# All nine embedding tiles computed in the routing stage, none behind the experts

## The edit

The number of tiles computed in the routing, `EB`, goes from 6 to 9, so none is left behind the experts, and the second copy of the embedding weights and inputs is no longer loaded. The number of result buffers, `KEPT`, goes from 5 to 4; each has a semaphore for its stores, and is written again when its last store has landed. The input is loaded in three transfers instead of two. The closing reads all nine tiles back from the DRAM tensor, and since its order begins with tile `EB % 9`, it now runs in the order 0 to 8 instead of 6, 7, 8, 0 to 5.

```diff
--- before.py
+++ after.py
@@ -1652,7 +1652,7 @@
         LATE = KD * D + D
         late = room("late_weights", LATE, es)
         wpg, gfB = late.take(KD, D), late.take(D)
-        EB, KEPT = 6, 5
+        EB, KEPT = NT + 1, 4
         late.at = 0
         wpp, pin = late.take(KE, D), late.take(EB, PLE)
         pTs, ppo = [late.take(KE, P) for _ in range(2)], [late.take(D) for _ in range(KEPT)]
@@ -1893,8 +1893,7 @@
         inputs_end = room("embedding_at_end", GU, es)
         wpgH = room("weights_high_at_end", 2 * GU, es, F32R).take(KD, D)
         wpgL = whole.take(KD, D)
-        wpp2, pin2 = inputs_end.take(KE, D), inputs_end.take(NT + 1 - EB, PLE)
-        pTs2 = [inputs_end.take(KE, P) for _ in range(2)]
+
         hf = [xg[3], xg[2]] + [wd[1][:, k] for k in range(2)]
         first = [wgu[0].rearrange("p i k n -> p (i k n)")[:, n * D:(n + 1) * D] for n in range(4)]
         y0, y1 = first[0:2], first[2:4]
@@ -1921,7 +1920,7 @@
             def _(sp):
                 w_gate = I["w_ple_gate"][0].rearrange("(p k) n -> p k n", k=KD)
                 sp.dma_start(rc, I["cst"][:, C_END:]).then_inc(S("rc"), 16)
-                sp.wait_ge(S("p_in"), 32)
+                sp.wait_ge(S("p_in"), 48)
                 for u in range(U):
                     load_gate_up(sp, u, u)
                     if u < 2:
@@ -1931,8 +1930,8 @@
                     for u in range(U):
                         next_gate_up(sp, slot(n, u), sp.snap(n * U + u), 4 * U * n + 4 * u - 12)
                         next_down(sp, slot(n, u - 2), sp.snap(n * U + u - 2))
-                    sp.wait_ge(S("pp_first"), 16)
-                    sp.wait_ge(S("pp_out"), 16 * (EB - 1))
+                    for i in range(KEPT):
+                        sp.wait_ge(S(f"pp_out{i}"), 16 * ((EB + KEPT - 1 - i) // KEPT))
                     settle(sp)
                     sp.dma_start(wpg[:, bass.ds(sp.snap(n - 1), 1)], w_gate[:, bass.ds(sp.snap(n - 1), 1)]).then_inc(S("wpg"), 16)
 
@@ -1944,9 +1943,7 @@
                 next_down(sp, slot(NE // U, -2), NE - 2)
                 sp.dma_start(wpg[:, KD - 1], w_gate[:, KD - 1]).then_inc(S("wpg"), 16)
                 sp.wait_ge(S("wL"), 4 * (NE - 2))
-                sp.dma_start(wpp2, I["w_ple_proj"][0].rearrange("(k p) n -> p k n", p=P)).then_inc(S("p_late"), 16)
-                sp.dma_start(pin2[:, 0:NT - EB], I["p_prompt"][0, 0, EB * P:].rearrange("(t p) n -> p t n", p=P)).then_inc(S("p_late"), 16)
-                sp.dma_start(pin2[0:DEC, NT - EB], I["p_sample"][0, :, 0, :]).then_inc(S("p_late"), 16)
+
                 sp.dma_start(gfB, I["norm_final"].partition_broadcast(P)).then_inc(S("gf"), 16)
                 next_down(sp, slot(NE // U, -1), NE - 1)
                 next_down(sp, slot(NE // U, 0), more)
@@ -1982,19 +1979,21 @@
 
                 def load_embedding(t):
                     R, rows = closing(t)
-                    sp.wait_ge(S("pg"), t - 2)
+                    if t >= 3:
+                        sp.wait_ge(S("pg"), t - 2)
                     sp.dma_start(pp[t % 3][0:R], pp_d[rows, :]).then_inc(S(f"pp{t % 3}"), 16)
 
                 sp.wait_ge(S("scattered"), 1)
                 load_outputs(0)
                 load_outputs(1)
+                for t in range(2):
+                    load_embedding(t)
                 for t in range(2, NTT):
                     if t >= 4:
                         sp.wait_ge(S("h3"), t - 3)
                         load_rows(t)
                     load_outputs(t)
-                    if t >= NTT - EB:
-                        load_embedding(t)
+                    load_embedding(t)
 
             @block.gpsimd
             def _(g):
@@ -2061,7 +2060,7 @@
                 def turn_embedding(t, R):
                     if t:
                         pe.wait_ge(S("pT"), t)
-                    src = pin[0:R, t] if t < EB else pin2[0:R, t - EB]
+                    src = pin[0:R, t]
                     for k in range(KE):
                         mm = nc.tensor.transpose(bank(3)[:, k * P:k * P + R], src[:, k * P:(k + 1) * P], ident[0:R, 0:R])
                     mm.then_inc(S("pT_ps"), 1)
@@ -2070,7 +2069,7 @@
                     pe.wait_ge(S("pT"), t + 1)
                     if t >= 2:
                         pe.wait_ge(S("pp_kept"), t - 1)
-                    x, w = (pTs[t % 2], wpp) if t < EB else (pTs2[t % 2], wpp2)
+                    x, w = pTs[t % 2], wpp
                     for m in range(2):
                         for k in range(KE):
                             mm = nc.tensor.matmul(bank(4 + 2 * (t % 2) + m)[0:R], x[:, k, 0:R], w[:, k, m * 512:(m + 1) * 512], start=(k == 0), stop=(k == KE - 1))
@@ -2082,7 +2081,7 @@
                             turn_embedding(t + 1, P if t + 1 < NT else DEC)
                         embedding(t, P if t < NT else DEC)
 
-                pe.wait_ge(S("p_in"), 32)
+                pe.wait_ge(S("p_in"), 48)
                 turn_embedding(0, P)
 
                 pe.wait_ge(S("mask"), 1)
@@ -2136,10 +2135,7 @@
 
                 overflow(pe, count, alone)
 
-                pe.wait_ge(S("p_late"), 48)
-                turn_embedding(EB, P)
                 pe.wait_ge(S("blocks_out"), 1)
-                embeddings(EB, NTT, NTT)
 
                 def turn(t):
                     pe.wait_ge(S("h2"), t + 1)
@@ -2343,10 +2339,7 @@
 
                 def gated(t):
                     v.wait_ge(S("sgf"), t + 1)
-                    if t < NTT - EB:
-                        v.wait_ge(S("pp_kept"), EB + t + 1)
-                    else:
-                        v.wait_ge(S(f"pp{t % 3}"), 16 * (t // 3))
+                    v.wait_ge(S(f"pp{t % 3}"), 16 * (t // 3) + 16)
                     V.tensor_tensor(sgf[t % 2], sgf[t % 2], pp[t % 3], ALU.mult).then_inc(S("pg"), 1)
                     v.wait_ge(S("pg"), t + 1)
                     V.tensor_tensor(sgf[t % 2], sgf[t % 2], hf[t % 4], ALU.add).then_inc(S("h3"), 1)
@@ -2385,7 +2378,8 @@
 
             @block.scalar
             def _(act):
-                act.dma_start(pin, I["p_prompt"][0, 0, 0:EB * P].rearrange("(t p) n -> p t n", p=P)).then_inc(S("p_in"), 16)
+                act.dma_start(pin[:, 0:NT], I["p_prompt"][0, 0].rearrange("(t p) n -> p t n", p=P)).then_inc(S("p_in"), 16)
+                act.dma_start(pin[0:DEC, NT], I["p_sample"][0, :, 0, :]).then_inc(S("p_in"), 16)
                 act.dma_start(wpp, I["w_ple_proj"][0].rearrange("(k p) n -> p k n", p=P)).then_inc(S("p_in"), 16)
                 act.wait_ge(S("exg"), 1)
                 nc.scalar.activation(exg, exg, ACT.Exp)
@@ -2396,24 +2390,23 @@
                     act.wait_ge(S("pT_ps"), t + 1)
                     if t >= 2:
                         act.wait_ge(S("pp_ps"), t - 1)
-                    x = pTs[t % 2] if t < EB else pTs2[t % 2]
+                    x = pTs[t % 2]
                     nc.scalar.activation(x[:, :, 0:R], bank(3)[:, 0:KE * P].rearrange("p (k c) -> p k c", c=P)[:, :, 0:R], ACT.Copy).then_inc(S("pT"), 1)
 
                 def keep_embedding(t, R):
                     act.wait_ge(S("pp_ps"), t + 1)
-                    out = ppo[t % KEPT] if t < EB else pp[t - EB]
-                    if t == KEPT:
-                        act.wait_ge(S("pp_first"), 16)
+                    out = ppo[t % KEPT]
+                    if t >= KEPT:
+                        act.wait_ge(S(f"pp_out{t % KEPT}"), 16 * (t // KEPT))
                     nc.scalar.activation(out[0:R], flat(4 + 2 * (t % 2), 2)[0:R], ACT.Copy).then_inc(S("pp_kept"), 1)
-                    if t < EB:
-                        act.wait_ge(S("pp_kept"), t + 1)
-                        act.dma_start(pp_d[t * P:t * P + R, :], out[0:R]).then_inc(S("pp_out" if t else "pp_first"), 16)
+                    act.wait_ge(S("pp_kept"), t + 1)
+                    act.dma_start(pp_d[t * P:t * P + R, :], out[0:R]).then_inc(S(f"pp_out{t % KEPT}"), 16)
 
                 keep_turned(0, P)
                 for t in range(EB):
                     if t + 1 < EB:
-                        keep_turned(t + 1, P)
-                    keep_embedding(t, P)
+                        keep_turned(t + 1, P if t + 1 < NT else DEC)
+                    keep_embedding(t, P if t < NT else DEC)
                     if 1 <= t <= 4:
                         high_weights(act, slot(0, 0), (t - 1,))
                 count = blocks_left(act)
@@ -2489,12 +2482,7 @@
                     act.wait_ge(S("of"), t + 1)
                     act.dma_start(O["y_prompt"][0, rows, :] if R == P else O["y_sample"][:, 0, :], of[t % 2][0:R]).then_inc(S(f"out{t % 2}"), 16)
 
-                keep_turned(EB, P)
-                for t in range(EB, NT):
-                    keep_turned(t + 1, P if t + 1 < NT else DEC)
-                    keep_embedding(t, P)
                 square_in(0)
-                keep_embedding(NT, DEC)
                 high(0)
                 square_in(1)
                 for t in range(NTT + 1):
```

## What the kernel has to compute

```python
h = h + concat(...) @ w_out
h = h + hier_moe(rmsnorm(h, norm_ffn), w_rg, w_re, w_gate, w_up, w_down)
h = h + (p.astype(h.dtype) @ w_pp) * jax.nn.sigmoid(rmsnorm(h, norm_ple) @ w_pg)
...
y = rmsnorm(h, norm_final)
```

## The kernel as it stood

| What | Value |
|---|---|
| median of three runs | 1307.28 us (1307.05 to 1309.15) |
| the profiled execution's own time | 1312.34 us |
| its span in the profile | 1310.5 us |
| TensorE matmul busy (PE) | 1211.2 us, 92% of the span |
| VectorE busy (DVE) | 761.4 us, 58% |
| ScalarE busy (ACT) | 580.9 us, 44% |
| last stage begins | about 781.7 us |
| share of PE L2076 (embedding matmuls) in the chain of waits | 2% |
| share of PE L2170 (closing gate matmuls) in the chain of waits | 7% |
| HBM traffic | 183.33 MB read, 45.68 MB written |

### Its profile

One profiled execution on the slowest core, in us unless ns is written; L12 is line 12 of the kernel. 1 busy time (PEld: TensorE's weight loads), 2 busy tenths in 40 slices (PEclk: granted clock), 3 DMA queues, 4 the chain that ended last, 5 costly groups with the idle time before them and its releaser, 6 DMA issues. The chain is left out here.

```text
span 1310.5 us, 23308 instructions
## 1 busy us (share of the span) xinstructions
PE 1211.2 (92%) x8623; PEld 913.4 (70%) x8623; DVE 761.4 (58%) x1366; ACT 580.9 (44%) x1048; POOL 196.0 (15%) x270
## 2 busy tenths in 40 slices
PE   5999999994899999999999868799999999999996
PEld 4568999994566776767767635567776667656885
DVE  2323555451746648658567328577777677765564
ACT  3322223420433443444344312677777677774332
POOL 1000000001011211211112000222332223210110
PEclk9999999997998999999999988899999999999999
DMA  6212325325520320311302129489999999962651
GB/s 211 83 54 66 97 84 150 101 62 104 179 71 2 101 84 16 100 52 48 100 7 77 49 68 384 167 303 364 379 362 383 367 378 365 356 238 99 222 180 65
DMA packets 92075, 215.51 MB, mean 164 GB/s; under 512 B 14955, under 2 KB 57659, under 8 KB 79086
## 3 DMA queue, kind: packets, MB, share of 16 engines
q1 hardware_dynamic: 74206, 171.91, 38.1%
q10 hardware_dynamic: 8320, 26.07, 5.4%
q0 software_dynamic: 9504, 16.93, 3.4%
HBM read 183.33 MB, written 45.68 MB: 175 GB/s over the span
## 5 line engine op out<-in xcount | busy, mean ns | idle before, releaser
L1829 DVE SCALAR_TENSOR_TENSOR expert_parts<-expert_weights,lasting,expert_parts 128x512 fp32r<-128x512 f32 x264 | 181.7, 747 | 47.1 <-ACT expert_parts L1821 30.3
L795 PE MATMUL psum<-split_parts 128*128 128x344 f32 x1224 | 196.6, 321 | 0.0
L1773 PE MATMUL psum<-expert_parts,row_parts 128*128 128x512 f32 x792 | 192.5, 399 | 4.2 <-DVE row_parts L1802 3.8
L795 PEld LDWEIGHTS psum<-split_parts 128*128 128x128 f32 x1224 | 193.8, 188 | 1.1 <-issue 0.6
L1821 ACT ACTIVATE expert_parts<-expert_weights,lasting 128x512 fp32r<-128x512 f32 x264 | 173.1, 713 | 29.0 <-DMA expert_weights<-in_w_up 16.4
L1773 PEld LDWEIGHTS psum<-expert_parts,row_parts 128*128 128x128 f32 x792 | 148.5, 191 | 35.8 <-DVE row_parts L1802 4.0
L1791 PE MATMUL psum<-expert_weights,experts 128*128 128x512 f32 x264 | 119.2, 594 | 3.6 <-DMA expert_weights<-in_w_down 2.5
L1445 PE MATMUL psum<-mix 128*128 128x512 f32 x256 | 121.1, 618 | 0.7 <-ACT mix L1311 0.7
L1496 PEld LDWEIGHTS psum<-mix 64*64 64x64 f32 x2560 | 85.4, 135 | 41.8 <-issue 41.5
L1496 PE MATMUL psum<-mix 64*64 64x64 f32 x2560 | 96.4, 222 | 14.6 <-DVE mix L1148 8.6
L1006 POOL TENSOR_TENSOR mix<-mix,lasting 128x8 f32<-128x8 f32 (+2 forms) x33 | 44.0, 1343 | 318.1 <-DVE mix L1104 243.3
(11 more groups left out here) (393 smaller groups left out, 1745.3 us busy)
## 6 DMA issues: line engine op xcount, KB each, us to landing
expert_weights<-in_w_gate SPq DMA_DIRECT2D x33, 1024.0 KB, 10.2
expert_weights<-in_w_up SPq DMA_DIRECT2D x33, 1024.0 KB, 22.0
expert_weights<-in_w_down SPq DMA_DIRECT2D x33, 1024.0 KB, 15.5
project<-in_w_in SPq DMA_DIRECT2D x18, 512.0 KB, 5.0
expert_weights<-ye_d SPq DMA_DIRECT2D x16, 512.0 KB, 5.8
conv_out_d<-project ACTq DMA_DIRECT2D x12, 512.0 KB, 3.1
mix<-conv_out_d SPq DMA_DIRECT2D x8, 768.0 KB, 7.5
until_mixed<-in_x_prompt SPq DMA_DIRECT2D x8, 512.0 KB, 4.9
```

Of the source, the lines that this page charges most:

```text
L795: mm = nc.tensor.matmul(thirds(u)[:, b], w[:, u, k, :], x[:, k, b * TB:(b + 1) * TB], start=(i == 0 and k == 0), stop=(i == 2 and k == KD ...
L1773: mm = nc.tensor.matmul(bank(2 + s.v), x[s.v][:, k, :], w[:, k], start=(k == 0 and i == 0), stop=(k == KD - 1 and i == 2))
L1829: mm = nc.vector.scalar_tensor_tensor(wguL[:, k].rearrange("p (i n) -> p i n", i=2), wgu[s.u][:, :, k], g_ffn[:, k:k + 1], wguH[:, k].bitc ...
```

## Timing with the edit

The kernel now needs 0.99% more time.

The kernel after takes 1322.14 us (median of three runs, 1321.01 to 1325.73) against 1307.28 us before: 14.9 us more, ratio 1.0099 with a 95% interval of 1.0058 to 1.0139. The profiled execution spans 1323.9 us against 1310.5 us, 13.4 us more.

What follows compares the result with a forecast made beforehand. The prediction took TensorE to lead the chain where the change acts. Its terms, 11.0 + 1.0 - 1.7 - 1.2 = +9.1 us, led to a forecast of 1316.2 us, range 1312.0 to 1319.5.

Steps and rivals of the forecast that it cites:

- Three more tiles cost 11.0 us in the routing.: Routing, behind the table of blocks: three more embedding tiles in TensorE's row, 3 x (3.44 + 0.22) = 11.0 us added.
- The weight stream cannot use the pause, so the delay is carried through the experts.: Expert weight loads during the longer routing: all slots full, refills wait for the first expert's down projection; no gain.
- The four result buffers do not stall.: Embedding result buffers in the routing: no stall expected, as a store has some 14 us to land.
- The larger input load costs 1.0 us.: Input load ahead of the routing: grows from 1.77 to 2.04 MB, at most 1.1 us, taken as 1.0 us added.
- Without the tiles behind the experts, the closing's gate starts 1.7 us sooner.: Behind the experts: the removed 11 us of TensorE largely fill a wait; first gate matmul about 1.7 us sooner.
- The last store, of 8 rows instead of 128, ends 1.2 us sooner.: End of the kernel: the smaller last store takes back 1.2 us of the 4.0 us behind its issue.
- The strongest way to the other side: Expert loop: weight stream alone sets its end, 11.0 us vanish, 1.3 MB less loaded late, about 3.5 us; about 1302 us.

## Afterwards

### Why the prediction was wrong

The forecast was 1316.2 us, 9 us slower, with a range up to 1319.5 us; it became 1322.1 us. Direction and main cause were right. Two small terms failed: one for work removed behind the experts, which left out the clock that TensorE falls to when it is idle and so had the wrong sign, and one for the last store, which gave back nothing.

The main cause of the slowdown is that three embedding tiles were moved from a wait into the chain. In the routing TensorE runs the tiles one after the other and the first expert cannot start until the last is done. Each tile takes 3.44 us of matmuls and 0.22 us of transposes, and from the first tile behind the table of blocks to the first expert's up-projection the time went from 15.39 to 26.89 us: 11.5 us. With the same three tiles left out of the changed kernel and all else kept, it was 15.39 us again, and the kernel took 1310.89 us against 1309.07 us of the kernel before (ratio 1.0016, 0.9995 to 1.0037), while the changed kernel measured 1.0099 times the kernel before in both of its sets of runs.

- "Three more tiles cost 11.0 us in the routing." Right: 11.5 us.
- "The weight stream cannot use the pause, so the delay is carried through the experts." Right: from the first up-projection to the copy of the last expert's result the loop took 345.70 us before and 346.11 us after. One refill did use the pause, without gain: the gate and up weights issued at about 827 us in both kernels landed some 7 us into the first expert before, and ahead of it after; from 842 to 856 us the DMA share was then 0.00.
- "The four result buffers do not stall." Right: in the chain the tiles follow one another at 3.66 us without a wait.
- "The larger input load costs 1.0 us." Not settled. The load grew from 1.84 to 2.11 MB (the forecast had 1.77 and 2.04, which scales to the same 1.1 us). TensorE started 7.68 us behind the stage's start before and 9.24 us after, but in other traces 8.41 us with the small load and 8.42 to 8.81 us with the large one; with the three late tiles' inputs loaded behind the rest it was 8.24 us.
- "Without the tiles behind the experts, the closing's gate starts 1.7 us sooner." This step failed. The closing's transposes did come 1.75 us closer to the last expert's copy (11.34 instead of 13.09 us). But the tiles had also kept TensorE at full clock. Without them it was idle for 11.9 us, the granted clock fell from 1.00 of full speed to 0.50, and the first closing tile's transposes took 1.96 instead of 1.10 us and the first 24 of its gate matmuls 8.46 instead of 5.77 us. The term is not -1.7 but -1.75 + 3.55 = +1.8 us in this trace, and -1.79 + 2.20 = +0.4 us in a second trace of the same kernel. The kernel before with only these tiles left out shows it alone: 1.82 us less ahead of the closing, 3.03 us more in it. And in the changed kernel with matmuls on constants that kept TensorE busy right up to the closing, the transposes and the gate matmuls were back at 0.90 and 5.77 us.
- "The last store, of 8 rows instead of 128, ends 1.2 us sooner." This step failed too: from its issue to the end it is 4.4 us in both kernels. The bytes were out about 1.1 us sooner (the DMA engines were done 1.25 us behind the issue instead of 2.36 us), but the end of the execution did not follow them.

With the two failed terms put right by the first trace, the sum of the forecast is 11.0 + 1.0 + 1.8 + 0 = 13.8 us. Between the medians it was 14.9 us in the first set of runs and 13.3 us in a later one (1322.94 against 1309.69 us). Traced from the start of the last stage, the changed kernel was 16.5 us longer in one trace and 13.9 us in another of the same program; 1.6 us of that difference is the table's matmuls (7.71 and 6.09 us), which ran at the half clock for longer in the first. So the sum comes out to within the scatter of the runs and no closer. That it is near the 13.4 us between the first two spans is luck, since these contain 3.1 us by which the unchanged stages ahead happened to be shorter. (The forecast's own sum of 9.1 us on 1307.28 gives 1316.4, not 1316.2 us.)

The clock was there to be read before the result. The trace of the kernel before shows a granted clock of 0.52 at the counting matmuls, behind 11.77 us in which TensorE was idle for the input load (window and length; busy time and records of PE, PEld, DVE, ACT, POOL; clock, DMA share, GB/s):

```profile
789.50:795.90 6.40, 6.40 (x24) 5.86 (x25) 2.27 (x13) 0.38 (x1) 0.00 (x0) 0.52 0.84 315
```

Removing work from TensorE in a wait of 11 us should have been priced with this row. The page "TensorE: Matmul & The Clock Gate" of the Trainium skill, in "Part 1: The HAM clock gate", says that half clock is the default and that activity releases it; these traces agree, with 0.50 behind the idle stretch and 1.00 later, among the gate matmuls.

The strongest way to the other side, a weight stream that alone sets the end of the loop and hides the 11 us, did not come about: the expert loop kept its length, 343.95 to 347.20 us in eight traces of the two kernels and their variants.

### What to carry to other kernels

Work that fills a wait is free where it stands and costs its full time where its engine leads the chain, so look for the wait that a piece of work sits in before moving it out: here taking away 11 us of TensorE work behind the experts gave back only 1.8 us of waiting, and in the routing it cost 11.5 us. Before emptying TensorE in a wait, read the granted clock behind comparable idle stretches and add the next tile at half clock to the sum. When the stages ahead of the change scatter by more than the effect, compare the parts of the changed stage from that stage's start.

### What the runs showed of the hardware that was not expected

Leaving TensorE idle behind the experts cost more than the wait that its work had filled: 2.2 to 3.6 us at the half clock in five traces without work there, against 1.8 us. Matmuls on constants that ended 1.2 us ahead of the closing's transposes did not help: TensorE idled for another 2.4 us between transposes and gate, and the clock went from 1.00 to 0.50 there. In the kernel before, where TensorE was busy right up to the transposes, the same wait between transposes and gate left the clock at 1.00.

The last store of 8 rows (32 KB) ended the span 4.40 us behind its issue (1323.9 - 1319.50), the one of 128 rows (512 KB) 4.36 us (1310.5 - 1306.14). The DMA engines had moved the bytes 1.25 and 2.36 us behind the issue; what the rest of that time is, the traces do not show.

The last stage of programs with the same code ahead of it started anywhere between 772.3 and 786.1 us, and the time of the kernel before ranged from 1302.9 to 1314.1 us over 24 runs.
